# Neighbourhood attention of a two-block transformer kernel: two heads per step, true transposes, results split at once

### What does this kernel compute?

```python
s_loc = jnp.einsum("brqhd,brkhd->bhrqk", qg, kg).astype(jnp.float32) * scale + bias[None]
s_ctx = jnp.einsum("brqhd,bchd->bhrqc", qg, k_ctx).astype(jnp.float32) * scale
p = jax.nn.softmax(jnp.concatenate([s_loc, s_ctx], axis=-1), axis=-1).astype(v.dtype)
o = (jnp.einsum("bhrqk,brkhd->brqhd", p[..., :n_loc], vg)
     + jnp.einsum("bhrqc,bchd->brqhd", p[..., n_loc:], v_ctx))
...
mix_lat = jnp.concatenate([fourier_mix(uf, w_fourier[i]), conv_module(uc, *conv_p),
                           neighbourhood_attention(q, k, v, k_ctx, v_ctx, na_rpb[i])], axis=-1)
h_lat = h_lat + g1 * (mix_lat @ w_out[i])
```

### What was edited?

Only the attention, its tables and the hand-over to `wo1` are rewritten; all other stages keep their code.

- **Steps.** 32 steps (`NA_STEPS`), each with both heads of a pair for one tile, written out without a device loop. `scores(n)` alternates the heads, head 0 (partitions 0 to 63) into banks 0-1 and head 1 (64 to 127) into banks 2-3. `values(n)` alternates them too, into the two partition halves of one bank. Scores of step n+1 wait for all reductions of step n, since there is one score buffer per head.
- **No staging.** Q, K and V are read from `pt1` and `ckv` where they lie. V of all pairs is transposed to one tile `vt`: pair 0 before the Fourier products, pair 1 just ahead of the loop, pairs 2 and 3 in five portions (`v_rest`) in steps 1 to 5.
- **Softmax.** Scores are made with a negative scale and the table is subtracted from the mask, so that a minimum is taken: two fused instructions per head (local keys with the table, context with a tile of zeros), the second starting from the first's minimum. One exponential per head over all 768 or 896 columns. VectorE's reciprocal gives 1/sum; GpSimd multiplies the probabilities by it in place.
- **Transposes.** `turned` is a real transpose (against `ident`), three `probt` buffers.
- **Result.** VectorE writes the high part of the 128x128 result and then the low part (`na_h`, `na_l`). The Fourier and convolution tiles are split by GpSimd, before and during the loop (`mix_piece`). `wo1` reads both kinds through `mul_mix`.
- GpSimd masks a pair's tables in portions during the pair before. The token slabs and the next `w_out` rows are loaded once pair 1 is done.

```diff
+                act.wait_ge(sem("na_biased"), 4 * n + 2 * h + 2)
+                act.activation(prob[n % 2][h][:, 0:w], prob[n % 2][h][:, 0:w], ACT.Exp, scale=-1.0, bias=st_min[:, e:e + 1],
+                               accum_out=st_den[:, e:e + 1]).then_inc(sem("na_exp"), 1)
...
+            for n in range(NA_STEPS + 1):
+                if n:
+                    na_copy(n - 1, 0)
+                if n < NA_STEPS:
+                    na_exp(n, 0)
+                if n:
+                    na_copy(n - 1, 1)
+                if n < NA_STEPS:
+                    na_exp(n, 1)
+                if 1 <= n <= 5:
+                    act.wait_ge(sem("v_turned"), 3 + n)
+                    v0 = 2 * VT + 4 * (n - 1)
+                    act.activation(vt[:, v0:v0 + 4, :], PS[:, 6 + n % 2, :].rearrange("p (t c) -> p t c", c=P), ACT.Copy
+                                   ).then_inc(sem("vt_set"), 1)
...
+            for n in range(NA_STEPS):
+                for h in range(2):
+                    pool.wait_ge(sem("na_rec"), 2 * n + h + 1)
+                    w = WIN_N[t] + CTX
+                    pool.tensor_scalar(prob[n % 2][h][:, 0:w], prob[n % 2][h][:, 0:w], st_rec[:, 2 * (n % 2) + h:2 * (n % 2) + h + 1],
+                                       None, ALU.mult).then_inc(sem("na_norm"), 1)
...
+                dve.tensor_tensor_reduce(dst[:, 0:w], bank2(2 * h)[:, 0:w], bias, 1.0, -BIG, ALU.add, ALU.min,
+                                         st_loc[:, e:e + 1]).then_inc(sem("na_biased"), 1)
+                dve.wait_ge(sem("na_biased"), 4 * n + 2 * h + 1)
+                dve.tensor_tensor_reduce(dst[:, w:w + CTX], bank2(2 * h)[:, w:w + CTX], na_zero[:, :], 1.0, st_loc[:, e:e + 1],
+                                         ALU.add, ALU.min, st_min[:, e:e + 1]).then_inc(sem("na_biased"), 1)
...
+                dve.tensor_copy(high, src).then_inc(sem("na_high"), 1)
+                dve.wait_ge(sem("na_high"), n + 1)
+                dve.tensor_tensor(low, src, high.bitcast(F32), ALU.subtract).then_inc(sem("na_o"), 1)
...
-                    for c in range((WIN_N[n % 8] + CTX) // P):
-                        mm = pe.matmul(bank2(4)[:, c * P:(c + 1) * P], prob[n % 2][:, c * P:(c + 1) * P], rdiag[n % 2][:, :],
+                for c in range((WIN_N[n % TT] + CTX) // P):
+                    mm = pe.transpose(bank2(4)[:, c * P:(c + 1) * P], prob[n % 2][h][:, c * P:(c + 1) * P], ident)
...
+            scores(0)
+            for n in range(NA_STEPS):
+                if n + 1 < NA_STEPS:
+                    scores(n + 1)
+                turned(n, 0)
+                if n:
+                    values(n - 1)
+                if 1 <= n <= 5:
+                    v_rest(n)
+                turned(n, 1)
+            values(NA_STEPS - 1)
```

More of the change, by code:

```diff
@@ L1472, in x_add @@
+            dve.wait_ge(sem("bias_set"), BIAS_AT[0] + 10)
+            for n in range(NA_STEPS + 2):
+                if n < NA_STEPS:
+                    for h in range(2):
+                        biased(n, h)
+                    divided(n, 0)
+                if n >= 2:
+                    result(n - 2)
+                if n < NA_STEPS:
+                    divided(n, 1)
             def x_add(u, s):
@@ L1898, in _, with v_turn @@
             mul_up(pe, K0 + 7, 1, hn1_h, hn1_l, extra=CTX)
+            def v_turn(dst, p, tiles):
+                for n, t in enumerate(tiles):
+                    src = pt1[:, V0 + p, t * P:(t + 1) * P] if t < TT else ckv[:, PAIRS + p, (t - TT) * P:(t - TT + 1) * P]
+                    mm = pe.transpose(dst[:, n * P:(n + 1) * P], src, ident)
+                return mm
+            pe.wait_ge(up_evac, W_IN_TILES + 1)
+            v_turn(bank2(0), 0, range(TT)).then_inc(sem("v_turned"), 1)
             pe.wait_ge(up_evac, W_IN_TILES + 2)
@@ new lines, in turned, with values @@
+            def turned(n, h):
+                j = 2 * n + h
+                pe.wait_ge(sem("na_norm"), j + 1)
+                if j:
+                    pe.wait_ge(sem("probt_set"), j)
+                else:
+                    pe.wait_ge(sem("vt_set"), 2)
+                for c in range((WIN_N[n % TT] + CTX) // P):
+                    mm = pe.transpose(bank2(4)[:, c * P:(c + 1) * P], prob[n % 2][h][:, c * P:(c + 1) * P], ident)
+                mm.then_inc(sem("na_turned"), 1)
+            def values(n):
+                p, t = divmod(n, TT)
+                pe.wait_ge(sem("probt_set"), 2 * n + 2)
+                if n >= 2:
+                    pe.wait_ge(sem("na_o"), n - 1)
+                if n <= 5:
+                    pe.wait_ge(sem("vt_set"), 3 + n)
+                tiles = [WIN_U[t] // 2 + c for c in range(WIN_N[t] // P)] + [TT, TT + 1]
+                for c, kt in enumerate(tiles):
+                    for h in range(2):
+                        rows = slice(h * DH, (h + 1) * DH)
+                        mm = pe.matmul(PS[rows, 6 + n % 2, 0:P], vt[:, p * VT + kt, rows], probt[(2 * n + h) % 3][:, c * P:(c + 1) * P],
+                                       start=(c == 0), stop=(c == len(tiles) - 1))
+                mm.then_inc(sem("na_pv"), 1)
```

358 lines of the change are left out of this document (158 added, 200 removed).

### What does the profiler show before the change?

The page is one execution under the profiler, slowest core; times in us unless marked ns, Lnnn a source line. Parts: engine busy times, 40 slices in busy tenths (PEclk is TensorE's granted clock), DMA queues, the critical chain, the costliest instruction groups (busy, mean ns, idle before and its releaser), DMA issues.

```text
span 2820.7 us, 33645 instructions
## 1 busy us (share of the span) xinstructions
PE 2630.5 (93%) x12587; PEld 2130.0 (76%) x12587; DVE 1286.9 (46%) x1809; ACT 641.6 (23%) x1014; POOL 806.8 (29%) x450
## 2 busy tenths in 40 slices
PE   6997999999989999999999799997789999999997
PEld 4886657777768787878787688886568888888885
DVE  4786124434335344444446743555463333333336
ACT  4110224444332101111111411163340101011102
POOL 1236211100113424242323333301443333333331
PEclk9998999999989999999999899998889999999998
DMA  6621300000221222222222022102321111111112
GB/s 257 214 81 42 105 1 14 15 1 1 78 79 55 102 70 86 84 72 89 67 89 82 23 104 63 42 23 79 104 84 51 46 51 45 52 59 53 45 43 114
DMA packets 202036, 195.00 MB, mean 69 GB/s; under 512 B 19360, under 2 KB 180256, under 8 KB 201376
## 3 DMA queue, kind: packets, MB, share of 16 engines
q1 hardware_dynamic: 199824, 187.05, 20.8%
q10 hardware_dynamic: 2128, 6.82, 0.9%
HBM read 176.45 MB, written 16.81 MB: 69 GB/s over the span
## 4 chain that ended last, share of the span: by engine, by line
PE 77%; DVE 7%; DMA 5%; POOL 5%; issue 4%; ACT 2%; SPq 0%; ACTq 0%; POOLq 0%; DVEq 0%
PE ps_all L443 36%; PE ps_all L479 19%; PE ps_all L1964 4%; PE ps_all L1954 3%; PE ps_all L1977 3%; DMA b_w_raw<-mlp_w 3%; DVE b_ada_acc L1497 2%; PE ps_all L460 2%; PE ps_all L2142 1%; POOL b_dn_h L423 1%; PE ps_all L2128 1%; POOL b_up_h L408 1%; POOL b_dn_l L426 1%; PE ps_all L2153 1%; DMA b_xtok<-x 1%
## 5 line engine op out<-in xcount | busy, mean ns | idle before, releaser
L443 PE MATMUL ps_all<-b_hn_h,b_up_h 128*128 128x512 f32 (+1 forms) x1760 | 533.6, 387 | 20.5 <-POOL b_up_l L411 19.3
L443 PE MATMUL ps_all<-b_hn_h,b_up_l 128*128 128x512 f32 (+1 forms) x1760 | 531.1, 386 | 0.0
L443 PE MATMUL ps_all<-b_hn_l,b_up_h 128*128 128x512 f32 (+1 forms) x1760 | 531.1, 386 | 0.0
L408 POOL TENSOR_SCALAR b_up_h<-b_w_raw 128x1024 fp32r<-128x1024 f32 (+1 forms) x130 | 173.6, 1335 | 1127.8 <-PE ps_all L443 857.2
L443 PEld LDWEIGHTS ps_all<-b_hn_h,b_up_h 128*128 128x128 f32 x1760 | 326.1, 188 | 88.7 <-issue 21.1
L443 PEld LDWEIGHTS ps_all<-b_hn_h,b_up_l 128*128 128x128 f32 x1760 | 326.6, 188 | 67.0
L443 PEld LDWEIGHTS ps_all<-b_hn_l,b_up_h 128*128 128x128 f32 x1760 | 326.5, 188 | 67.0
L479 PE MATMUL ps_all<-b_hid_h,b_dn_h 128*128 128x512 f32 x800 | 315.5, 394 | 22.5 <-DVE b_xt L1517 19.4
L411 POOL TENSOR_TENSOR b_up_l<-b_w_raw,b_up_h 128x1024 fp32r<-128x1024 f32 (+1 forms) x130 | 316.5, 2435 | 10.8
L479 PE MATMUL ps_all<-b_hid_l,b_dn_h 128*128 128x512 f32 x800 | 311.6, 390 | 0.0
L479 PE MATMUL ps_all<-b_hid_h,b_dn_l 128*128 128x512 f32 x800 | 311.4, 389 | 0.0
(11 more groups left out here) (306 smaller groups left out, 3267.0 us busy)
## 6 DMA issues: line engine op xcount, KB each, us to landing
b_w_raw<-mlp_w SPq DMA_DIRECT2D x64, 512.0 KB, 4.9
b_ada_in<-w_ada SPq DMA_DIRECT2D x16, 1536.0 KB, 7.0
b_w_raw<-w_up SPq DMA_DIRECT2D x44, 512.0 KB, 3.8
b_w_raw<-w_in SPq DMA_DIRECT2D x38, 512.0 KB, 3.9
b_ada_in<-ada_w SPq DMA_DIRECT2D x8, 2048.0 KB, 8.0
b_w_raw<-w_down SPq DMA_DIRECT2D x22, 512.0 KB, 3.5
xt_spill<-b_xt SPq DMA_DIRECT2D x2, 4096.0 KB, 13.0
b_xt<-xt_spill SPq DMA_DIRECT2D x2, 4096.0 KB, 12.6
```

What stands on the lines that cost most here:

```text
L408: pool.tensor_scalar(up_h[:, slot, 0:n], w_raw[:, slot, 0:n], 0.0, 1.0, ALU.add, ALU.mult).then_inc(raw_split, 1)
L443: mm = pe.matmul(dst, w[:, slot, k * P:(k + 1) * P], x[:, k, c:c + width], start=(k == 0 and n == 0), stop=(k == kt - 1 and n == 2))
```

### How long did it take before?

| | us |
|---|---|
| median of 3 runs | 2826.53 |
| lowest, highest | 2819.58, 2833.52 |
| span of the profiled execution | 2820.7 |
| attention loop in it, first score product to last value product | 383.1 to 721.4 |
| PE busy, share of the span | 93% |
| DVE, ACT, POOL busy | 46%, 23%, 29% |

### What happened to the run time?

Faster: a run takes 4.9% less time than it did.

The changed kernel takes 2690.1 us (median of 4 runs, 2689.3 to 2691.9) against 2826.6 for the kernel before: a ratio of 0.951, 95% interval 0.949 to 0.953. That is 136.5 us less, where 147.8 were forecast from the profiled span. The predicted 2679 is 11 us too low, inside the range. The profiled execution spans 2688.3 us.

The account below looks back on a forecast made before the run. TensorE's matmuls bound the old attention loop; the new loop, 173 + 6 + 11.5 + 3 = 193.5 us against 338.3, gains 144.8, plus 3.0 before `wo1`. Span 2820.7 - 147.8 = 2672.9, plus 5.8 to the median: 2679 us, range 2655 to 2738.

Parts of the forecast that it names:

- Transposes: TensorE's turning of probabilities in the attention loop: real transposes instead of products, 0.87 or 0.98 us a head.
- Scores: Score products in the attention loop: both heads run at the same time, 1.6 or 1.8 us a step.
- Values: Value products in the attention loop: two heads side by side in column halves, 1.7 or 1.9 us a step.
- Rival 1: Value products: the column halves don't overlap, 2.9 and 3.3 us a step, kernel 2719 us; chance 0.27.
- Rival 2: Score products: alternating heads don't overlap, 1.4 and 1.6 us more a step; chance 0.06 with one half, 0.04 with both.
- GpSimd's sum: GpSimd's work in an attention step: two normalisations of 0.92 us and a table portion of 1.0, 2.9 us.
- rival 4: Normalisation in the loop: GpSimd is shut out beside VectorE, 6 us each, step 13 us, kernel 2922; chance 0.02.
- rival 3: Attention loop's waits: handovers and reductions with a register start cost 1 us more a step, kernel 2711; chance 0.05.
- The pace: Time per step of the new attention loop: taken as 5.4 us, 173 us over 32 steps.
- The ring: Waits from copy through exponential, reciprocal, reductions, scores, transposes and values, over two steps: 5.6 or 5.05 us a step.
- V: Steps 1 to 5: added V transposes 0.65 us and idle from ScalarE's order 1.6, together 11.5 us.
- Clock: Start of the attention loop: 3 us added for a lowered clock, which stood at 0.73 in the old first 12 us.

Follow-up runs that it names:

- The experiment with products: Probabilities turned by a product with the identity instead of a transpose, against the kernel with normalisation on VectorE and late V copies: 2703.5 us.

### Why was the prediction right, and where it was not?

*The views.* That TensorE bounded the old loop, and that the loop was where the time would go, holds: in the profiled execution it starts within 0.2 us of where it did, the part behind it differs by 4.0, and the 3.0 us gap went as forecast.

*Transposes* were priced at 0.87 and 0.98: measured 0.87 to 0.89 and 0.98 to 1.00 where TensorE waits ahead of them, 0.81 and 0.91 where it doesn't. The experiment with products adds 43.0 us to a kernel held by another ring; its blocks price the 416 at 0.12 each, where 0.109 was taken.

*Scores* were 1.6 and 1.8; they are 1.49 and 1.71, the low bound within 0.1: one head's time for both, with nothing added.

*Values* were 1.7 and 1.9, the disputed term; they are 1.46 and 1.68, at or under the floor I had set (1.5, 1.7). The column halves overlap fully. Rival 1 is wrong by all of its 1.2 to 1.4 us a step, and the factor of some 1.6 for two column tiles, an estimate from the table in TensorE: Matmul & The Clock Gate (Packing small matmuls) of the Trainium skill, was too low for this loop: two heads, 28 instructions, take 1.68 us where one head's fourteen took 1.67 before, a factor of 2. Rival 2 is wrong as well.

*The step that failed* is in the other engines: "GpSimd: 1,024 columns in 1.05, so 896 in 0.92". The row is of an instruction with two operations, and the normalisation has one. It costs 2.53 us, so GpSimd's sum of "2.9 a step" is 5.0 + 1.1 with 640 keys and 4.4 + 0.6 to 1.5 with 512, together 5.8 on average; the measured pace is 5.84. That is none of the four rivals: nearest is rival 4, whose place (the normalisation inside the ring) was right, and whose mechanism (GpSimd shut out by VectorE) was not, since the normalisation at 392.82 took its 2.20 us with VectorE idle. The 4.8 us that it named is where the kernel would end slower than before; GpSimd overtakes the forecast's pace of 5.4 much earlier, from (5.4 - 1.0) / 2 = 2.2 us each, and no rival had that case. The sign of rival 3, TensorE waiting for a normalisation in each step, did come, but the cause was this price and not the handovers.

*The pace* of 5.4 us a step was too slow for what it described and too fast for what came. With GpSimd's form repaired the pace is 4.89 us, 0.51 below the forecast: 16 us over 32 steps. With it as it is, the pace is 0.44 above: 14 us. So the forecast's closeness is in part two errors of opposite sign: with the price of the normalisation right for the form it assumed, 2679 would have been 20 us too high (2658.5 measured). That the number came within 11 us was luck in that measure.

*The ring* (5.6 and 5.05) was right in kind: it sets the pace as soon as VectorE also normalises (5.09), and with 640 keys it measures 10.8 us over two steps (11.2 forecast) with 0.6 of normalisation in each turn of it (exponential to exponential, 442.44 to 453.22 us, in the kernel with normalisation on VectorE and late V copies). The shorter ring through ScalarE's order was not seen; with the slow normalisation in it, it holds the last steps of the kernel after at 5.83.

*V.* Predicted 7.7 for the first steps, 2.3 above the pace. Measured 8.2 to 8.6, and 6.9 to 7.4 with the repaired form, 2.4 above its pace. The size was right. Of the part put down to ScalarE's order, 1.6, the later copies bring back 0.9 to 1.2 in four of the five steps, 1.7 in the first; the rest turned into the wait of the exponential behind the V copy.

*Clock.* 0.90 in the first 12 us of the loop, where it was 0.73 before; of the 3 us set aside, the 3.4 us at 1.2 GHz in the kernel after cost about half (score products of 1.71 us took 3.04, transposes of 0.81 took 1.19). From one profiled execution to the next it varies: 0 to 20.5 us of the new loops are at 1.2 GHz, all in their first 60 us. The old loop had 27.3 us of it, 17.1 of them in one stretch from 555.9 to 573.0, behind waits of TensorE at the middle of the loop (busy 8.7 of the 12 us from 548); that stretch has no like in the loop after.

### What carries over to other kernels?

A duration taken from a row holds for the form of that row: operation count, operands and types, not only opcode and size. Write GpSimd's `tensor_scalar` with two operations (add 0, then the multiplication): the single multiplication was 2.4 to 2.6 times as long here. When one engine stops being the bound, look again at the short rings through the others. And before calling an edit worthless (V copies, 0), compare the granted clock of both traces step by step: here a gain of 0.8 us a step was there, and 3.4 us stretches at half the clock took it back.

### What did the runs show of the hardware that was not expected?

- GpSimd's `tensor_scalar`, one input from SBUF: with a multiplication and an empty second operation 2.51 ns a column, with add 0 and multiply 0.85, whether in place or not, with a constant or a column of scalars. The Trainium skill (GPSIMD Engine Reference, Engine selection) calls elementwise work with one input roughly line rate on GpSimd. The second form is near VectorE (1.01 against 0.69 us for 896 columns), the first is not.
- VectorE's `tensor_scalar` over 896 columns takes 0.69 us alone and 1.48 us over a GpSimd product of two SBUF tiles, which itself keeps its 1.14 us. A GpSimd copy or one-input product beside it lengthens it too (768 columns, 0.62 alone, 0.87 to 0.91).
- Value products of two heads into two halves of the columns run at one head's price, 24 in 1.46 us. In turn they take 2.38 us.
- Score products on two halves of the rows overlap even when the heads are not alternated, if each has four instructions (512 and 256 columns; 1.50 against 1.49 us), and only in part if each has six (512, 128 and 256 columns; 2.68 against 1.71).
